# Two u tiles of the experts prepared one stage earlier, opening matmuls moved, and a store awaited by its readers

**Trace summary.** The page is one execution under the profiler, slowest core; times in us unless marked ns, Lnnn a source line. Parts: engine busy times, 40 slices in busy tenths (PEclk is TensorE's granted clock), DMA queues, the critical chain, the costliest instruction groups (busy, mean ns, idle before and its releaser), DMA issues. The chain is left out here.

```text
span 3599.2 us, 48794 instructions
## 1 busy us (share of the span) xinstructions
PE 3325.8 (92%) x16450; PEld 2711.9 (75%) x16450; DVE 1828.7 (51%) x3747; ACT 1303.8 (36%) x2181; POOL 1330.1 (37%) x830
## 2 busy tenths in 40 slices
PE   7999999899979999999999887899999878989999
PEld 6867777788878888888888654478878654578877
DVE  6404224897737777777775377432211316642211
ACT  4234433245533333333333224433323115633322
POOL 2323342288832222222221223434443215734443
PEclk8889999999989999999999988899999978999999
DMA  6321332245569999999993210123323230033322
GB/s 116 78 68 31 85 102 72 63 144 185 191 245 323 320 322 324 319 321 323 318 324 114 68 47 24 29 81 94 94 81 98 59 84 1 1 87 93 93 80 80
DMA packets 449577, 502.00 MB, mean 139 GB/s; under 512 B 71056, under 2 KB 393936, under 8 KB 431520
## 3 DMA queue, kind: packets, MB, share of 16 engines
q1 hardware_dynamic: 426144, 363.77, 33.8%
q0 software_dynamic: 18432, 134.23, 10.2%
q10 hardware_dynamic: 4864, 2.23, 0.3%
HBM read 458.06 MB, written 38.80 MB: 138 GB/s over the span
## 5 line engine op out<-in xcount | busy, mean ns | idle before, releaser
L124 POOL TENSOR_TENSOR w_low<-w_ring,w_high 128x1024 fp32r<-128x1024 f32 (+3 forms) x315 | 750.6, 2387 | 1236.5 <-ACT w_high L119 1236.3
L135 PE MATMUL ps<-h_low,w_high 128*128 128x512 f32 (+1 forms) x2496 | 959.2, 384 | 105.4 <-PEq L552 40.3
L136 PE MATMUL ps<-h_high,w_high 128*128 128x512 f32 (+1 forms) x2496 | 944.3, 378 | 0.0
L137 PE MATMUL ps<-h_high,w_low 128*128 128x512 f32 (+1 forms) x2496 | 942.4, 378 | 0.0
L135 PEld LDWEIGHTS ps<-h_low,w_high 128*128 128x128 f32 x2496 | 480.3, 192 | 193.0 <-POOLq L542 43.6
L136 PEld LDWEIGHTS ps<-h_high,w_high 128*128 128x128 f32 x2496 | 480.4, 192 | 74.8 <-issue 4.4
L137 PEld LDWEIGHTS ps<-h_high,w_low 128*128 128x128 f32 x2496 | 479.3, 192 | 69.5
L119 ACT ACTIVATE w_high<-w_ring 128x1024 fp32r<-128x1024 f32 (+3 forms) x315 | 321.4, 1026 | 148.3 <-PE ps L137 130.3
L2938 POOL DMA_INDIRECT ring<-in_peer_uv_dram,idx_now x125 | 169.3, 1355 | 530.8 <-DVE sums L3074 498.2
L135 PE MATMUL ps<-v_low,weighed_high 128*128 128x512 f32 x768 | 300.2, 391 | 0.2 <-DVE v_low L124 0.2
L136 PE MATMUL ps<-v_high,weighed_high 128*128 128x512 f32 x768 | 300.4, 391 | 0.0
(11 more groups left out here) (510 smaller groups left out, 5208.9 us busy)
## 6 DMA issues: line engine op xcount, KB each, us to landing
w_ring<-in_peer_uv_dram SPq DMA_DIRECT2D x128, 512.0 KB
u_raw<-in_peer_uT_dram SPq DMA_DIRECT2D x80, 512.0 KB, 5.8
w_ring<-in_peer_uT_dram SPq DMA_DIRECT2D x48, 512.0 KB, 3.8
peer_gates<-ring SPq DMA_DIRECT2D x12, 2048.0 KB, 7.6
gates<-peer_gates SPq DMA_DIRECT2D x32, 768.0 KB, 11.7
w_ring<-in_ffn_w_gate_dram SPq DMA_DIRECT2D x44, 512.0 KB, 3.8
w_ring<-in_ffn_w_up_dram SPq DMA_DIRECT2D x44, 512.0 KB, 3.8
w_ring<-in_w_in_dram SPq DMA_DIRECT2D x36, 512.0 KB, 3.9
```

The costliest lines, as they stand in the source:

```text
L124: return eng.tensor_tensor(rounded(low), whole, high, ALU.subtract)
L135: nc.tensor.matmul(out, rounded(w_high), rounded(x_low), start=start, stop=False, **more)
L136: nc.tensor.matmul(out, rounded(w_high), rounded(x_high), start=False, stop=False, **more)
L137: return nc.tensor.matmul(out, rounded(w_low), rounded(x_high), start=False, stop=stop, **more)
```

**Timings so far.**

| What | us |
|---|---|
| median of 3 runs | 3602.89 |
| lowest, highest run | 3586.57, 3603.39 |
| span of the profiled execution | 3599.2 |
| TensorE busy in that span | 3325.8 (92%) |
| TensorE busy from 1018 to 1030, end of the gates' stage | 12.00 of 12.00 |
| TensorE busy from 1030 to 1043 | 2.43 of 13.00 |
| TensorE busy from 1043 to 1050, the opening matmuls | 6.99 of 7.00 |
| TensorE busy from 1050 to 1069, the first scores | 8.39 of 19.00 |
| TensorE busy from 1200 to 1900, the experts' steps | 700.00 of 700.00 |

**Task.**

```python
def peer_ffn(h, w_query, sub_keys, u_tab, v_tab):
    q = (h @ w_query).reshape(bsz, seq, PEER_HEADS, 2, PEER_HALF)
    scores = jnp.einsum('blhcd,hckd->blhck', q, sub_keys)
    s_top, i_top = lax.top_k(scores, PEER_TOPK)
    ...
    best_s, pos = lax.top_k(cand_s, PEER_TOPK)
    expert_idx = jnp.take_along_axis(cand_i, pos, axis=-1)
    gates = jax.nn.softmax(best_s, axis=-1)
    ...
        u_sel = u_tab[i_blk]
        act = jax.nn.gelu(jnp.einsum('td,thkd->thk', h_blk, u_sel))
        w = (g_blk * act)
        return jnp.einsum('thk,thkd->td', w, v_tab[i_blk])
```

**Change tried.** Two more u tiles, those of chunks 0 and 1, are loaded and split behind the 48 early ones in the gates' stage. The experts' stage no longer loads and splits them; it raises their semaphores instead. The matmuls that open the six banks come after the first two scores and take their zeros from constant masks, no longer from the cleared sums. The semaphores of the gates' stores live on in the experts' stage. SyncE no longer waits for them at the end of the gates' stage; the first gates load, now split into 11 blocks and one, and the first gathers wait for them. The first turn of SyncE is written out ahead of its loop.

```diff
+AHEAD_U = min(EARLY_AT)
...
-        stored = [ctx.sem(f"stored{x}") for x in range(2)]
+        stored = route.stored
...
                 def load(m):
-                    if U_RING <= m < EARLY:
+                    if U_RING <= m < EARLY + AHEAD_U:
                         sp.wait_ge(u_low, m - U_RING + 1)
-                        sp.dma_start(u_raw[:, m % U_RING, :], w_early.uT[early_chunk(m), :, :]).then_inc(c.w_in[m % U_RING].sem, 16)
+                        sp.dma_start(u_raw[:, m % U_RING, :], w_early.uT[early_chunk(m) if m < EARLY else m - EARLY, :, :]).then_inc(c.w_in[m % U_RING].sem, 16)
...
                 store(BLOCKS - 1)
-                for x in range(2):
-                    sp.wait_ge(stored[x], 16 * (BLOCKS // 2))
                 for x in range(OUT_RING):
                     sp.wait_ge(hidden_out[x], 16 * (EARLY // OUT_RING))
...
                 def u_rest(m):
-                    if m < EARLY:
+                    if m < EARLY + AHEAD_U:
...
                 def u_split(m):
-                    if m < EARLY:
+                    if m < EARLY + AHEAD_U:
...
             @block.sync
             def _(sp):
...
-                with sp.Fori(0, TURNS) as r:
+                for n in range(AHEAD_U):
+                    sp.sem_inc(u_in[n], 16)
+
+                def gates_of(r, b, first, last):
+                    y = b // QUAD % 2
+                    sp.dma_start(gates[:, y, first:last, :], route.gates_all[first:last, :, bass.ds(r * (PER * TB) + b * TB, QUAD * TB)].rearrange("b p n -> p b n")
+                                 ).then_inc(gates_in[y], 16)
+
+                def step(r, b, opening=False):
+                    x = b % RAW
+                    if late(b) and not (opening and rank(b) < AHEAD_U):
+                        hold(sp, u_low, r * FULL + (rank(b) + 1), c.sp_tick)
+                        sp.dma_start(u_raw[:, rank(b) % U_RAW, :], uT[bass.ds(r * PER + b, 1), :, :].rearrange("a p n -> p (a n)")).then_inc(u_in[rank(b) % U_RAW], 16)
+                    if b % QUAD == 0:
+                        hold(sp, gated, r * PER + (b + QUAD), c.sp_tick)
+                        if opening and b == 0:
+                            sp.wait_ge(route.stored[0], 16 * (BLOCKS // 2))
+                            sp.wait_ge(route.stored[1], 16 * (BLOCKS // 2 - 1))
+                            gates_of(r, b, 0, BLOCKS - 1)
+                        else:
+                            gates_of(r, b, 0, BLOCKS)
+                    if not late(b):
...
+                    hold(sp, v_low, r * PER + (b + 1), c.sp_tick)
+                    sp.dma_start(v_raw[:, x, :], uv[bass.ds(r * (PER * P) + b * P, P), D:2 * D]).then_inc(v_in[x], 16)
+                    if opening and b == 0:
+                        sp.wait_ge(route.stored[1], 16 * (BLOCKS // 2))
+                        gates_of(r, b, BLOCKS - 1, BLOCKS)
+
+                for b in range(PER):
+                    step(0, b, True)
+                with sp.Fori(1, TURNS) as r:
                     for b in range(PER):
...
+                        step(r, b)
...
+                pool.wait_ge(route.stored[0], 16 * (BLOCKS // 2))
                 for n in range(RING - 1):
+                    if n == RING // 2:
+                        pool.wait_ge(route.stored[1], 16 * (BLOCKS // 2))
                     gather(n, route.idx[:, n:n + 1])
...
-                pe.wait_ge(zeroed, 1)
-                for bank in range(2 * DENSE):
-                    mm = nc.tensor.matmul(c.ps[:, bank, :], sums[:, 0, 0:P], sums[:, 0, 0:T], start=True, stop=True)
-                mm.then_inc(opened, 1)
-
...
                 score(0, 0)
                 score(0, 1)
+                for bank in range(2 * DENSE):
+                    mm = nc.tensor.matmul(c.ps[:, bank, :], c.mask_ident[:, :], c.mask_causal[:, 0:1].to_broadcast([P, T]), start=True, stop=True)
...
-                u_split(0, 0)
-                u_split(0, 1)
+                act.sem_inc(u_high, AHEAD_U)
...
-                dve.wait_ge(opened, 1)
...
-                u_rest(0, 0)
-                u_rest(0, 1)
+                dve.sem_inc(u_low, AHEAD_U)
```

More of the change, by code:

```diff
@@ L2513, in __init__ @@
         self.tables_in, self.less, self.exped, self.routed = (ctx.sem(n) for n in ("tables_in", "less", "exped", "routed"))
+        self.stored = [ctx.sem(f"stored{x}") for x in range(2)]
     def top16(self, step, n, values, at, source):
@@ L2850, in peer_gates @@
         for x in range(U_RING):
-            c.w_in[x].n += 16 * (EARLY // U_RING - 1)
+            c.w_in[x].n += 16 * (EARLY // U_RING - 1) + (16 if x < AHEAD_U else 0)
 def peer_experts(c, uT, uv, route, h_row, ring):
@@ L2891, in peer_experts @@
         gathered = [ctx.sem(f"gathered{s}") for s in range(RING)]
-        idx_set, dotted, acted, scaled, used, zeroed, opened, out_read, last_sum = (
-            ctx.sem(n) for n in ("idx_set", "dotted", "acted", "scaled", "used", "zeroed", "opened", "out_read", "last_sum"))
+        idx_set, dotted, acted, scaled, used, zeroed, out_read, last_sum = (
+            ctx.sem(n) for n in ("idx_set", "dotted", "acted", "scaled", "used", "zeroed", "out_read", "last_sum"))
         def turns(eng, body):
@@ L2913, in _ @@
                 sp.sem_inc(gated, 2 * QUAD)
-                with sp.Fori(0, TURNS) as r:
-                    for b in range(PER):
[L2916 to L2931, removed]
@@ new lines, in _ @@
+                for n in range(AHEAD_U):
[18 more added lines that the diff above has]
+                    if not late(b):
+                        e = EARLY_AT.index(b)
+                        hold(sp, gated, r * PER + (EARLY_AT[(e - 2) % ES] - (PER if e < 2 else 0) + 1 + 2 * QUAD), c.sp_tick)
+                        sp.dma_start(early[:, e % 2, :], route.early_all[bass.ds(r * ES + e, 1), :, :].rearrange("a p n -> p (a n)")).then_inc(early_in[e % 2], 16)
+                    hold(sp, v_low, r * PER + (b + 1), c.sp_tick)
[3 more added lines that the diff above has]
+                        gates_of(r, b, BLOCKS - 1, BLOCKS)
@@ L3053, in step @@
                         dve.wait_ge(w_low, r * PER + (b + 1))
-                    dve.wait_ge(gates_in[quad], r * (8 * (PER // QUAD)) + 16 * (b // QUAD // 2 + 1))
+                    dve.wait_ge(gates_in[quad], r * (8 * (PER // QUAD)) + 16 * (b // QUAD // 2 + 1) + (16 if quad == 0 else 0))
                     at = b % QUAD * TB
```

**After the run.** New time over old: 0.9972, so close to no change.

The changed kernel took 3588.01 us, the median of 20 runs (3579.34 to 3601.28), against 3597.7 us for 20 runs of the kernel before (3586.57 to 3609.4). The ratio is 0.9972 with a 95% interval of 0.9962 to 0.9983: about 10 us faster, less than 0.5%.

A forecast was written before the change was run, and what follows sets the result against it. The prediction took the hand-over between the gates' and experts' stages as the bound: step 0 13 us sooner, less about 1 us of VectorE's work, so 12 us off, to about 3590 us, range 3574 to 3596.

The forecast's parts named there:

- The store no longer awaited: Start of the experts' stage: without waiting for the store's 6.3 us it begins at about 1036.5, some 4.5 us sooner.
- The u tiles: Start of the experts' stage: two tiles, 1 MB, no longer loaded, 2.6 us at 395 GB/s, and their splits leave.
- The opening's 7 us: Before the first scores: 7 us of opening matmuls no longer precede them; two first scores, 4.4 us each, are hidden.
- What sets the new start: Experts' stage transfers: 8.2 MB from 1036.5, 21 us at 395 GB/s, to about 1057.5; third u tile's scores near 1060.
- The marks before and after: Step 0 on TensorE, about 4 us: counts as if begun at 1056 where it was 1069, 13 us sooner.
- The rival, the store held back by gathers: Stage hand-over: gathers delay the last store, the last gates block arrives after 1069; about 3607 us, slower, chance 0.04.

**Why the prediction came near, and which of its steps failed.**

Times here are counted, where nothing else is said, from the start of the last hidden gelu of the gates' stage, ScalarE's last operation on the early chunks there, in one profiled execution of each kernel. Step 0 is the first of the 128 steps of the experts' stage, counted from its first matmul; the last sum is VectorE's last accumulation, at the stage's end.

The main cause of the measured 10 us is the two u tiles that are loaded and split a stage earlier. With the store's wait and the opening matmuls put back, so that of the change little but the tiles is left (the gates load in two parts and the written-out first turn of SyncE stay), the last sum starts 8.4 us sooner than in the kernel before (886.7 against 895.1). With the tiles alone taken out of the change, 9.0 of the 10.4 us that the whole change gives there are gone (893.7 against 884.7). The forecast of 3590 us lay 2 us from the measured 3588.01, and part of that is luck: it took 12 us off a median of three runs, 3602.89, that lay 5.2 us above the 3597.7 of 20 runs, and 9.7 came off. Its account put the gain in the wrong places.

- **The store no longer awaited: a start of the stage some 4.5 us sooner. The start was nearly right; it was not worth 4.5 us.** The stage did begin 5.4 us sooner (at 6.9 instead of 12.3). But the forecast itself still counted 1.3 MB of the store among the bytes, 3.3 us at its 395 GB/s, which leaves about 1.2 us; and with the wait put back into the changed kernel the last sum moved by 0.6 us only, and step 0 even began 1.2 us sooner. What the earlier start gave went into the transfers: the store, now beside the first gates load, took 8.7 us instead of 6.3, and the gathers, issued from 1040.36 on the trace's clock, moved 0.02 MB until 1047, after the store's end.
- **The u tiles: 2.6 us of transfer for 1 MB, and their splits. This step failed: the term was far too small.** The tiles gave 8.4 to 9.0 us. Before, TensorE had to score the second tile ahead of step 0, and that tile was issued third, behind a v whose issue took 9.63 us; it was split at 33.8. With the kernel before changed in nothing but the order of issues, the second tile split at 22.0, the last sum came 3.9 us sooner. The prediction had read the late issue off the trace, but its sum priced the tiles' bytes and left out where they stood in the queue.
- **The opening's 7 us. The prediction took them off the path, and then let the scores be hidden; only the second holds.** With the opening put back ahead of the scores no mark moved by more than 0.1 us; TensorE's idle time before step 0 went from 9.74 to 5.82 us. Only where the store was awaited too did it cost anything, 1.4 us at the last sum (886.7 against 885.3).
- **What sets the new start: all bytes up to the third u tile, at 395 GB/s. This step failed in its order, and in part in its rate.** The engines moved 409 to 412 GB/s from 1047 to 1060.4, but only 275 from 1041 to 1047. And it was step 0's own gates and v that came late, at 27.3 to 27.5, with the last of the gathers: the gathers had 70 to 78% of the engines' time, and step 0 needs only the first of the four. With the other three held until the gates were in, step 0 began 7.3 us sooner and the last sum 5.0 us. The third u tile was forecast to give its scores at about 1060 on the clock of the trace before, which is 31; they began at 36.8, behind step 0.
- **The marks before and after. Both were set too early, and the errors partly cancelled.** The prediction counted step 0 of the kernel before from 1069, where TensorE was already without a gap; but it was still at the second tile's scores there, which ran from 1065.0 on, and step 0 began at 1071.6, 2.6 us later than counted. The third scores after came 5.7 us later than forecast. Step 0's matmuls took 5.9 us instead of 4.1, at a granted clock of 0.62 in that stretch (1060 to 1070), behind the 9.74 us of idle TensorE: 0.50 (1.2 GHz) from 1064 to 1067 and 1.00 (2.4 GHz) from 1068. The difference of the third scores, 46.9 less 36.8, is 10.1 us where 12 were forecast.
- **The rival, the store held back by gathers until the last gates block comes after 1069, slower. It did not happen.** The store was held up by 2.4 us, but not by gathers, which moved 0.02 MB meanwhile; with three of the four gathers held it took 9.0 us. The last gates block, 64 KB, took 13.7 us to land, beside the gathers. It came at about 1060, and nothing was slower.

The Trainium skill, "DMA: Bandwidth & Descriptors", section "Queues, rings and completion order", says that a transfer engine takes turns between the queues that have work, a packet at a time. By that rule, with both queues at work, the queue with the larger packets would get the larger share of bytes. If the packets that the profile counts are such packets, which no run shows, the trace agrees in direction from 1047 to 1055: the gathers moved 2.56 MB in 345 packets and SyncE's queue 0.70 MB in 556, 7.4 against 1.3 KB each. Equal turns it does not show, there or from 1041 to 1047, when the gathers, two of them issued, moved 2 packets against 1180.

**What to carry to other kernels.**

When a stage opens with all its transfers at once, count the bytes, and then ask in which order they land: what the first matmul needs competes with prefetches that nothing needs yet, on the other queue too. Removing a wait ahead of such a start gave little here (0.6 us), since the transfers behind it only began to share the engines earlier. Moving two tiles to a stage with transfer time to spare (the engines were 44% busy from 1000 to 1030, near the end of the gates' stage) gave over 8 us, and holding back prefetches another 5. Count two executions from a common event near the change before taking their difference.

**What the runs showed of the hardware that was not expected.**

- Gathers issued while the 2 MB store was under way stood still: the first was issued at 1040.36 and the gathers' queue moved no data from 1040.4 to 1046.9. With the store finished first, gathers issued from 1046.08 moved none until 1049, and 0.42 MB from 1049 to 1051: about 3 us of the wait pass without a store too. With the two u tiles back in the experts' stage gathers issued from 1039.64 moved none until 1044.9, the store's end. Why they stand still is not shown.
- An issue of a 512 KB load on SyncE's queue can hold that queue for 9 us: v's took 9.63 us before and 9.04 with the u tiles back, and 2.46 in the changed kernel. Everything behind it in SyncE's program waits. What holds the issue up is not shown.
